# First projections on rows not yet normalised, x read turned, routing by the eight largest

### What is the reference?

```python
def rms_norm(x, g):
    y = xf * lax.rsqrt(jnp.mean(xf * xf, axis=-1, keepdims=True) + RMS_EPS)
    return (y * g.astype(jnp.float32)).astype(x.dtype)

def hybrid_lru_mlstm_mixer(xn, ...):
    proj = xn @ w_in                       # xa, ga, q, k, v, o, ip, fp
    xa = causal_depthwise_conv(xa, conv_w, conv_b)
    ...

def diff_attention(xn, ...):
    q, k, v = jnp.split(xn @ w_qkv, [DIFF_WIDTH, 2 * DIFF_WIDTH], axis=-1)
    ...

def hierarchical_moe(xn, ...):
    group_logits = t @ w_group + b_group               # 4 groups
    group_prob = jax.nn.softmax(group_logits, axis=-1)
    g_idx = jnp.argmax(group_logits, axis=-1)
    in_group = e_logits of that group                  # 8 of 32 experts
    top_logits, top_idx = lax.top_k(in_group, 2)
    top_w = jax.nn.softmax(top_logits, axis=-1) * g_weight
    ...                                                # gated MLPs, weighted and added
```

### Which lines change?

Layer 0's x also comes turned from DRAM, and the parameter vectors come as columns. VectorE multiplies turned x by the gain (raw, which uses the memory of xs), and the first projection of each mixer (xa in layer 0, dq in layer 1) works on raw; its result is multiplied by the spread roots on the way out of PSUM. For the other projections xT is made from raw by two large VectorE operations. In layer 1 the turned h goes to raw through VectorE and ScalarE, two banks each. The weights of the first projection are laid out in two halves, and in layer 0 the first half is loaded ahead of h. The gates come after xa on TensorE; on VectorE their logarithms come after the convolution. The routing finds the experts with the instructions for the eight largest values and their positions. Of the four products that put h into the sums of the experts, two now come after the rank product.

```diff
@@ -99,7 +100,7 @@
 
 
 FILLS = (
-    ["columns"] + [f"norm0.{i}" for i in range(4)] + ["gates", "xa0", "xa1", "q0", "q1"]
+    ["xa0", "xa1", "gates", "q0", "q1"]
     + [f"lru{j}" for j in range(WT)] + ["k0", "k1", "v0", "v1", "cols_am", "mmax0", "sc0", "ga0", "mmax1", "sc1", "ga1",
                                         "mmax2", "sc2", "o0", "mmax3", "sc3", "o1"]
     + [f"mix0.{i}" for i in range(4)] + ["norm1.0", "norm1.1", "router0", "norm1.2", "norm1.3", "rank0", "total0"]
...
@@ -404,10 +410,9 @@
 
         @block.sync
         def _(sp):
-            for t in range(TT):
-                sp.dma_start(h[:, t, :], x[0, t * P:(t + 1) * P, :]).then_inc(x_loaded[t], 16)
-                if t == 0:
-                    sp.dma_start(rows[:, :], param_rows).then_inc(rows_loaded, 16)
+            sp.dma_start(cols[:, :], param_cols).then_inc(cols_loaded, 16)
+            for n in range(2):
+                sp.dma_start(raw[:, n * GH:(n + 1) * GH, :], x_turned[n]).then_inc(turned_loaded[n], 16)
 
             def small_parameters():
                 sp.wait_ge(blocks_zeroed, 1)
@@ -426,6 +431,14 @@
                     step = base + n
                     if step >= SLOTS:
                         sp.wait_ge(steps_done, slot_user(step) + 1)
+                    if step == 0:
+                        sp.dma_start(slot(0)[:, 0:SLOT // 2], mixer_slots[0, 0][:, 0:SLOT // 2])\
+                            .then_inc(half_loaded, 16)
+                        for t in range(TT):
+                            sp.dma_start(h[:, t, :], x[0, t * P:(t + 1) * P, :]).then_inc(x_loaded[t], 16)
+                        sp.dma_start(slot(0)[:, SLOT // 2:], mixer_slots[0, 0][:, SLOT // 2:])\
+                            .then_inc(loaded(0), 16)
+                        continue
                     sp.dma_start(slot(step), mixer_slots[layer, n]).then_inc(loaded(step), 16)
                     if step == 1:
                         small_parameters()
...
@@ -560,12 +575,8 @@
 
             def feature_major(n):
 
-
                 for t in range(TT):
-                    if n == 0:
-                        pe.wait_ge(x_loaded[t], 16)
-                    else:
-                        pe.wait_ge(h_ready, 4 + NH * (t + 1))
+                    pe.wait_ge(h_ready, 4 + NH * (t + 1))
                     for i in range(4):
                         if t == 0:
                             wait_free(pe, f"norm{n}.{i}")
@@ -575,12 +586,35 @@
                                                h[:, t, k * P:(k + 1) * P], ident[:, :])
                         if t == TT - 1:
                             full(ins, f"norm{n}.{i}")
-                if n == 0:
+
+            def spread_root(layer):
+
+                if layer == 0:
                     pe.wait_ge(consts_ready, 1)
-                pe.wait_ge(diag_ready, n // 2 + 1)
+                pe.wait_ge(diag_ready, layer + 1)
                 for t in range(TT):
                     ins = pe.matmul(root_ps[:, t * P:(t + 1) * P], ones[:, :], diag[:, t, :], start=True, stop=True)
                 ins.then_inc(root_spread, 1)
+
+            def project_raw(layer, i, name):
+
+                w = slot(layer * LAYER_STEPS).rearrange("p (i k n) -> p i k n", i=2, k=KT)
+                if layer == 0 and i == 0:
+                    pe.wait_ge(half_loaded, 16)
+                else:
+                    wait_slot(pe, layer * LAYER_STEPS)
+                wait_free(pe, name)
+                for c in range(2):
+                    for k in range(KT):
+                        if (i, c) == (0, 0):
+                            if layer == 1:
+                                if k % 2 == 0:
+                                    wait_read(pe, f"norm2.{k // 2}")
+                            elif k % GH == 0:
+                                pe.wait_ge(raw_ready, k // GH + 1)
+                        ins = pe.matmul(bank_of(name)[:, c * S:(c + 1) * S], w[:, i, k, c * P:(c + 1) * P],
+                                        raw[:, k, :], start=(k == 0), stop=(k == KT - 1))
+                full(ins, name)
 
             def stream_turned(layer, fills):
 
...
@@ -649,20 +676,19 @@
                     full(ins, name)
 
 
-            pe.wait_ge(ident_ready, 1)
-            pe.wait_ge(rows_loaded, 16)
-            full(pe.transpose(bank_of("columns")[:, 0:NR], rows[:, :], ident[0:NR, 0:NR]), "columns")
-            feature_major(0)
+            project_raw(0, 0, "xa0")
+            spread_root(0)
+            project_raw(0, 1, "xa1")
             pe.wait_ge(gates_loaded, 16 * GATE_LOADS)
             wait_free(pe, "gates")
+            pe.wait_ge(xT_ready, 1)
             for k in range(KT):
-                wait_xT(0, k)
                 for g in range(2):
                     ins = pe.matmul(bank_of("gates")[32 * g:32 * g + MH, 0:S], w_gate[:, k, g * MH:(g + 1) * MH],
                                     xT[:, k, :], start=(k == 0), stop=(k == KT - 1), skip_group_check=True)
             full(ins, "gates")
-            project_T(0, ["xa0", "xa1"])
             project_T(1, ["q0", "q1"])
+            pe.wait_ge(ident_ready, 1)
             pe.wait_ge(conv_done, 1)
             pe.wait_ge(blocks_loaded, 16 * BLOCKS)
             for j in range(WT):
@@ -826,10 +852,13 @@
 
                 pe.wait_ge(squares, 4 * (2 * layer + 2))
 
-                for n, a in enumerate(acc):
-                    ins = pe.matmul(a[:, :], ident[:, :], h[:, n // NH, (n % NH) * HALF:(n % NH + 1) * HALF],
-                                    start=True, stop=False, skip_group_check=True)
-                ins.then_inc(acc_set, 1)
+                def begin_sums(banks):
+                    for n in banks:
+                        ins = pe.matmul(acc[n][:, :], ident[:, :], h[:, n // NH, (n % NH) * HALF:(n % NH + 1) * HALF],
+                                        start=True, stop=False, skip_group_check=True)
+                    return ins
+
+                begin_sums(range(0, TT * NH // 2))
                 name = f"rank{layer}"
                 wait_free(pe, name)
                 pe.wait_ge(picked, layer + 1)
@@ -838,6 +867,7 @@
                           stop=False, skip_group_check=True)
                 full(pe.matmul(bank[:, NE:2 * NE], ones[:, :], both[:, 0, :], start=False, stop=True,
                                skip_group_check=True), name)
+                begin_sums(range(TT * NH // 2, TT * NH)).then_inc(acc_set, 1)
                 name = f"total{layer}"
                 wait_free(pe, name)
                 for t in range(TT):
@@ -892,7 +922,10 @@
 
             feature_major(2)
             s1 = LAYER_STEPS
-            project_T(s1, ["dq0", "dq1"], norm=2)
+            project_raw(1, 0, "dq0")
+            spread_root(1)
+            project_raw(1, 1, "dq1")
+            pe.wait_ge(xT_ready, 2)
             project_T(s1 + 1, ["dk0", "dk1"])
             project_N(s1 + 2, ["dv0", "dv1"])
 
...
@@ -1045,19 +1078,14 @@
 
 
             norm_squares(0)
-            act.wait_ge(cols_ready, 1)
             act.wait_ge(lam_abs, 1)
             act.activation(l1b, l1a, ACT.Exp, scale=-1.0).then_inc(lam_exp, 1)
+            wait_full(act, "xa1")
+            step_done()
+            copy_fill(pair(qT, 0), "q0")
             act.wait_ge(f_abs, 1)
             act.activation(gr[2], gr[2], ACT.Exp, scale=-1.0).then_inc(f_exp, 1)
-            for i in range(2):
-                name = f"xa{i}"
-                wait_full(act, name)
...
+            act.wait_ge(c4_ready, 1)
             for j in range(WT):
                 ins = act.activation(r_g[:, j, :], r_g[:, j, :], ACT.Tanh, scale=c4[:, j:j + 1])
             ins.then_inc(lru_tanh, 1)
@@ -1146,6 +1175,8 @@
 
 
             norm_squares(2)
+            turned(2, 1, R_MIX + KT, raw)
+            turned(2, 3, R_MIX + KT, raw)
             act.wait_ge(lsum_ready, 1)
             act.activation(lsum, lsum, ACT.Exp).then_inc(lsum_exp, 1)
 
@@ -1158,7 +1189,9 @@
                 if i % 2:
                     step_done()
 
-            for name in ("dq0", "dq1", "dk0", "dk1", "dv0", "dv1"):
+            wait_full(act, "dq1")
+            step_done()
+            for name in ("dk0", "dk1", "dv0", "dv1"):
                 attend_copy(name)
 
             def unit_exp(hd):
...
-                    ins = dve.scalar_tensor_tensor(out=xT[:, k, :], in0=bank_of(name)[:, c * S:(c + 1) * S],
-                                                   scalar=cols[:, at_k:at_k + 1], in1=spread_roots, op0=ALU.mult,
-                                                   op1=ALU.mult)
-                    if c:
-                        free(ins, name)
-
-            def turned(n, i, at):
+
+            def rooted(dst, name):
+
+                wait_full(dve, name)
+                free(dve.tensor_tensor(dst, bank_of(name)[:, :].rearrange("p (a s) -> p a s", a=2),
+                                       spread_roots.unsqueeze(1).broadcast_to([P, 2, S]), ALU.mult), name)
+
+            def scaled():
+
```

(182 more changed lines are left out.)

50 lines of the change are left out of this document (22 added, 28 removed).

### What did one profiled run look like?

One profiled execution on the slowest core, in us unless ns is written; L12 is line 12 of the kernel. 1 busy time (PEld: TensorE's weight loads), 2 busy tenths in 40 slices (PEclk: granted clock), 3 DMA queues, 4 the chain that ended last, 5 costly groups with the idle time before them and its releaser, 6 DMA issues.

```text
span 1188.2 us, 11429 instructions
## 1 busy us (share of the span) xinstructions
PE 881.7 (74%) x5061; PEld 399.5 (34%) x5061; DVE 207.4 (17%) x481; ACT 109.7 (9%) x261; POOL 15.5 (1%) x34
## 2 busy tenths in 40 slices
PE   7999998856575657575699998897666676666654
PEld 5868443212121212121286755432121221122111
DVE  5544231101010101010113152311010101010102
ACT  1312110000000000000202232000000000000001
POOL 1000000000000000000000000000000000000000
PEclk9999999989888988888899989998797978797978
DMA  9943679999999999999995316799999999999995
GB/s 365 427 190 107 247 292 430 427 427 429 427 428 427 429 428 427 429 426 428 426 430 221 143 71 262 302 428 428 427 428 428 427 427 429 426 429 427 429 426 224
DMA packets 32485, 440.43 MB, mean 371 GB/s; under 512 B 4836, under 2 KB 5040, under 8 KB 5808
## 3 DMA queue, kind: packets, MB, share of 16 engines
q1 hardware_dynamic: 32128, 439.08, 88.2%
q10 hardware_dynamic: 304, 0.56, 0.1%
HBM read 438.58 MB, written 1.05 MB: 370 GB/s over the span
## 4 chain that ended last, share of the span: by engine, by line
DMA 55%; PE 39%; DVE 3%; issue 1%; ACT 1%; POOL 0%; SPq 0%; POOLq 0%; DVEq 0%
DMA ring<-in_moe_slots 55%; PE bank L636 11%; PE bank L781 8%; PE bank L811 4%; PE bank L647 3%; PE bank L732 3%; PE bank L765 3%; PE bank L953 1%; PE bank L822 1%; PE bank L909 1%; PE bank L603 1%; PE bank L927 1%; PE bank L661 0%; DMA hx<-in_x 0%; DVE arena L1575 0%
## 5 line engine op out<-in xcount | busy, mean ns | idle before, releaser
L781 PE MATMUL bank<-ring,arena 128*32 128x512 f32 x2016 | 302.5, 736 | 162.6 <-DMA ring<-in_moe_slots 162.6
L781 PEld LDWEIGHTS bank<-ring,arena 128*32 128x32 f32 x2016 | 62.3, 123 | 367.8 <-DMA ring<-in_moe_slots 229.8
L811 PE MATMUL bank<-ring,arena 128*32 128x512 f32 x960 | 128.5, 671 | 73.0 <-DMA ring<-in_moe_slots 63.4
L636 PE MATMUL bank<-hx,ring 128*128 128x256 f32 x576 | 128.3, 383 | 1.6 <-DVE hx L1261 1.5
L636 PEld LDWEIGHTS bank<-hx,ring 128*128 128x128 f32 x576 | 109.8, 192 | 17.5 <-issue 2.6
L1551 DVE TENSOR_TENSOR arena<-bank,cols 128x512 f32<-128x512 f32 x32 | 22.1, 691 | 354.9 <-PE bank L765 354.9
L811 PEld LDWEIGHTS bank<-ring,arena 128*32 128x32 f32 x960 | 29.2, 117 | 158.8 <-DMA ring<-in_moe_slots 90.5
L765 PEld LDWEIGHTS bank<-arena,xs 128*128 128x128 f32 x512 | 64.9, 207 | 35.0 <-issue 33.3
L765 PE MATMUL bank<-arena,xs 128*128 128x128 f32 x512 | 70.2, 296 | 2.7 <-DVE small L1518 1.5
L822 PE MATMUL bank<-arena 128*128 128x512 f32 x128 | 64.1, 646 | 0.0
L1114 ACT ACTIVATE arena<-bank 128x512 f32<-128x512 f32 x16 | 9.6, 597 | 572.6 <-PE bank L781 572.6
(11 more groups left out here) (233 smaller groups left out, 461.4 us busy)
## 6 DMA issues: line engine op xcount, KB each, us to landing
ring<-in_moe_slots SPq DMA_DIRECT2D x186, 2048.0 KB, 40.6
ring<-in_mixer_slots SPq DMA_DIRECT2D x16, 2048.0 KB, 36.4
arena<-in_moe_slots SPq DMA_DIRECT2D x4, 2048.0 KB, 10.0
hx<-in_moe_slots SPq DMA_DIRECT2D x2, 2048.0 KB, 8.1
hx<-in_x SPq DMA_DIRECT2D x2, 512.0 KB, 4.2
out<-xs SPq DMA_DIRECT2D x2, 512.0 KB, 2.6
arena<-in_final_norm_g ACTq DMA_DIRECT2D x1, 512.0 KB, 3.6
w_route<-in_route_weights SPq DMA_DIRECT2D x1, 288.0 KB, 13.1
```

Source lines behind the costliest of these rows:

```text
L636: ins = pe.matmul(bank_of(name)[:, c * S:(c + 1) * S], w[:, k, n:n + P], xT[:, k, :], start=(k == 0), stop=(k == KT - 1))
L781: ins = pe.matmul(hy[half][e * CAP:(e + 1) * CAP, :], xg[buf][:, n, e * CAP:(e + 1) * CAP], slot_e(base + n)[:, e, half * HALF:(half + 1) ...
L811: ins = pe.matmul(hy[half][e * CAP:(e + 1) * CAP, :], hT[:, n, e * CAP:(e + 1) * CAP], slot_e(base + j)[:, e, half * HALF:(half + 1) * HAL ...
```

### How fast was the old version?

| | |
|---|---|
| median time | 1190.26 us |
| the profiled execution: its own time, its span | 1189.91 us, 1188.2 us |
| busy: TensorE, VectorE, ScalarE, GpSimd | 881.7, 207.4, 109.7, 15.5 us |
| moved by DMA | 440.43 MB, mean 371 GB/s |
| chain that ended last, by engine | DMA 55%, TensorE 39%, VectorE 3%, waits for nothing shown 1%, ScalarE 1% |
| granted TensorE clock, mean over the span | 0.897 of full speed |

### What did the forecast say?

The weight stream paces the expert stretches; TensorE and short serial chains bound the mixers and routing ahead. Start 2, layer 1 2.8, routing 1.6 and clock 1 sum to 7.4 us off 1190.3: 1183.0 us, range 1178.5 to 1187.0.

### Faster or slower?

The kernel now needs 0.71% less time.

The changed kernel takes 1182.81 us in the median (four runs, 1182.66 to 1182.93), against 1190.18 us before (four runs, 1189.64 to 1192.71): 7.4 us less. The ratio is 0.9929 with a 95% interval of 0.9912 to 0.9947, which is 8.5 us less (6.3 to 10.5). The profiled execution took 1182.84 us, its span is 1181.1 us, and the granted TensorE clock is 0.895 in the mean, as before (0.897).

A forecast was written before the change was run, and what follows sets the result against it.

The forecast's parts named there:

- The start: Layer 0's first projections: TensorE begins at about 9 us, q ends at about 43 instead of 44.94; saves 2 us.
- Layer 1: Layer 1's first projection starts near 592 us without mean, root and spread ahead of it; saves 2.5 to 3 us.
- Routing chain: Logits to gather: eight fewer VectorE operations save about 2 us, only 0.6 to 1 arrives per layer; 1.6 us counted.
- Clock: At the gather, clock 0.66: fewer gaps ahead may spare the 1.6 us dip in some places; 1 us counted.
- three places: The change's places on the path of mixers and routing ahead of the expert weight stream, the routing counted twice.
- The forecast way to slower: Layer 0's projections: late gate logarithms delay ScalarE's tanh and PSUM banks, TensorE stalls 10 us, giving 1194 us; slower 0.05.

### Why was the prediction right, and which term was off?

The prediction was 1183.0 us, in a range of 1178.5 to 1187.0, and 1182.81 was measured. The largest single cause is the routing. Made alone it takes 5.0 us off (ratio 0.9958, 0.9944 to 0.9973). Of this 1.3 is a shorter chain in the trace of the whole (1.5 in its own). The greater part is that the gather of the experts' rows runs at full clock in both layers, 3.8 us instead of 5.4 in the profile of the kernel before, 3.2 us in all. Second is layer 1's first projection, which starts earlier (3.0 us when made alone), third the start (1.3 us alone, with 0 in its interval, and 2.2 in the trace of the whole).

**The start, 2 us forecast, 2.17 in the trace.** The forecast added up an earlier begin of TensorE, the projections, the gates, the root's spreading and some slow clock. TensorE began at 8.84 us (forecast 9), the gates took 3.55 (3.5), and q ended at 42.77 (about 43), where it was 44.94 before. What sets the 8.84 is the landing of the first half of this projection's weights: the chain has 6.62 us of DMA right ahead of it. The forecast counted 1.7 us for slow clock; the first half projection took 9.01 us where the second took 6.91, so 2.1. The root's spreading took 0.44, not 0.7, and the two misses nearly cancel. In two other traces with the same start this half landed later and q ended at 43.33 and 43.55 us, so 2.17 is at the upper end: 1.4 to 2.2.

**Layer 1, 2.5 to 3 us forecast, 2.9 in the trace and 3.0 (1.1 to 4.9) when made alone.** The forecast took the mean of squares, the root and its spreading out of the wait ahead of the first projection. It started 1.37 us after the last copy of h out of PSUM, not 4.72, and 0.44 us of spreading came back in its middle. The scaling of xT ended at 598.2 us, and dk began at 602.25.

**Routing chain, 1.6 us forecast, 1.26 in the trace.** The forecast had eight operations fewer on VectorE, worth 2 us, of which two of the sums of the experts, now put behind the rank product, would hold back the greater part. VectorE's picks did get 2 us faster, with seven fewer on the chain (16 for 23): from the logits to the rank product 5.26 us before (151.64 to 156.90), 3.25 after (149.46 to 152.71). Of it 0.81 and 0.45 us arrived at the gather, since the two sums now stand between the rank product and the one that gives the totals, as forecast. With all four sums put ahead of the rank product again, 4.76 us pass from the router's products to the gather, for 6.31 in the changed kernel, and the kernel took 1178.87 us (ratio to the kernel before 0.9906, 0.9889 to 0.9922). So the split of the sums holds back 1.5 us in each layer.

**Clock, 1 us forecast: this term was mis-sized.** The forecast took fewer gaps ahead of the gather as something that may spare the low clock in some of three places. It spared it in both gathers, 1.60 + 1.65 = 3.2 us. Measured against the other three traces with slow gathers it is 4.0 to 4.5 us, as the gather of layer 1 took 6.4 to 6.8 us in them. Between the sums and the gather TensorE was idle for 1.79 + 0.78 us before and for 1.49 + 0.27 after. That idle time is the cause was shown by seven discarded products in the 1.79 us wait of the otherwise unchanged kernel before: gathers of 3.8 us, granted clock 1.00 for 0.66, and the time down by 3.1 us (ratio 0.9974, 0.9961 to 0.9987). Four traces of kernels with the old routing and its gap (the kernel before twice, and the start and layer 1 made alone) show gathers of 5.3 to 6.8 us; four with the faster picks or the filled gap show 3.8. One of the latter has the faster picks and all four sums ahead of the rank product, so the splitting of the sums is not what keeps the clock up. The Trainium skill ("TensorE: Matmul & The Clock Gate", Part 1) states that half rate is the default state and that activity lifts it; the sixteen gathers of these eight traces agree, at a clock of 0.54 to 0.71 with the old gap and of 1.00 with more activity or less idle time ahead of them.

**Why the total still fell on 1183.** The terms as measured, 2.2 + 2.9 + 1.3 + 3.2, make 9.6 us; the two profiles differ by 7.1. The first profile of the kernel before held low clock worth 1.7 us in its dq projection, which a second profile of the same program did not have. Against that, the attention took 3.8 us longer after (106.69 us for 102.93), nearly all of it in products that ran at low clock (14.34 us for 10.85), and the remaining stretches 0.4: 9.6 + 1.7 - 3.8 - 0.4 = 7.1. The attention's code is unchanged, and the five other traces of kernels that differ from the kernel before in one part or in nothing read 104.07 to 106.72 us, the longest of them with only the routing changed. So 102.93 was the short end of what the old code shows, and whether the change itself puts low clock there is open. The ratio of the runs, 0.9929 (0.9912 to 0.9947), is 6.3 to 10.5 us and holds both numbers. So a clock term that was too small by 2.2 us or more and low clock elsewhere that was not forecast lay against each other, and the closeness of the total is in part luck.

**The forecast way to slower** was that VectorE's later gate logarithms would hold up ScalarE and then TensorE by 10 us in layer 0's projections. From the end of q to the logits 106.69 us passed, for 106.70 before: nothing of it arrived.

### What carries over to other kernels?

Where a normalisation is a factor per row, the product can start on the unnormalised rows and the factor can be put on while leaving PSUM: the chain of mean, root and spread then runs beside it, here worth 1.3 to 3 us at each of the two places when made alone, the smaller one hardly clear of zero. Ahead of a short burst on TensorE look at its idle time as well as at the chain: a wait of 1.8 us cost another 1.4 to 3.0 us in the burst behind it, and products whose result is thrown away took that back. And work moved off a waiting place must not be put between two links of the same chain: with the sums all ahead the gather came 2.0 and 2.4 us sooner after the router's products than in the kernel before, and the two sums behind the rank product took back 1.5 of it. And one profile of each kernel is not enough to put a difference of 1 to 4 us in one stretch down to the change: stretches whose code was the same differed by as much.

### What did the runs show of the hardware?

- A stretch of low clock cost 1.4 to 3.0 us where TensorE was busy (29.55 us for 27.86; gathers of 5.26 to 6.76 for 3.81; output products of 8.80 to 10.13 for 7.11). Some of them keep their place with the program (the gathers, slow in four traces of four with the old gap), others come or go between two executions of the same program (the dq projection, 29.55 and 27.86 us; the last output products of the attention, 7.11 and 8.80 us).
- The first work of the kernel on TensorE is slow without the granted clock showing it: 7 products of 256 columns fall at least in part in 10 to 12 us and 11 in 14 to 16 us, and the clock reads 1.00 in both. The first half projection lost 2.1 us by it. Before the change it fell on transposes (16 of them in 3.62 us, for 2.04 at the layer boundary) that were done before the root was.
- The two instructions for the eight largest (one per tile, 32 values each) took 0.29 us and the search for their positions some 0.4 us. With the comparison that makes both masks it was 1.1 us (151.23 to 152.31), where the two rounds of maximum and comparison took 2.7 us (153.76 to 156.51).
